# VectorE's order for the last two attention units, and TensorE's output blocks around their transposes

**Trace summary.** One profiled execution on the slowest core, in us unless ns is written; L12 is line 12 of the kernel. 1 busy time (PEld: TensorE's weight loads), 2 busy tenths in 40 slices (PEclk: granted clock), 3 DMA queues, 4 the chain that ended last, 5 costly groups with the idle time before them and its releaser, 6 DMA issues.

```text
span 1523.0 us, 23786 instructions
## 1 busy us (share of the span) xinstructions
PE 1464.4 (96%) x9390; PEld 1211.1 (80%) x9390; DVE 864.5 (57%) x1256; ACT 611.0 (40%) x768; POOL 515.9 (34%) x380
## 2 busy tenths in 40 slices
PE   6999998999999999999999999999999999999999
PEld 5887877898888888889776898888888897777667
DVE  7777777477656660155576676556620273565741
ACT  3555563353232222136555342232221355554541
POOL 3000004205545554532211244545453533422222
PEclk9999999999999999999999999999999999999999
DMA  8412121503232223232202113232323222321111
GB/s 226 123 71 71 70 80 43 212 2 111 84 108 91 102 85 123 96 111 84 83 29 83 56 56 111 83 110 83 110 83 110 97 84 83 116 82 70 70 56 56
DMA packets 22592, 137.24 MB, mean 90 GB/s; under 512 B 2488, under 2 KB 4840, under 8 KB 7280
## 3 DMA queue, kind: packets, MB, share of 16 engines
q1 hardware_dynamic: 17280, 124.79, 23.1%
q10 hardware_dynamic: 5232, 11.32, 3.0%
HBM read 131.89 MB, written 4.21 MB: 89 GB/s over the span
## 4 chain that ended last, share of the span: by engine, by line
issue 41%; PE 38%; POOL 15%; DVE 3%; ACT 1%; DVEq 1%; DMA 0%; ACTq 0%; POOLq 0%; SPq 0%
PE pair L482 12%; PE pair L483 11%; PE pair L484 11%; POOL WL L446 8%; POOL WL L455 6%; PE pair L1070 1%; PE pair L1057 1%; PE pair L989 1%; PE pair L1047 1%; ACT WH L1177 1%; DMA RAW<-stream 0%; DVE PL L2189 0%; DVE SY L1843 0%; DVE SS L1850 0%; DVEq L1874 0%
## 5 line engine op out<-in xcount | busy, mean ns | idle before, releaser
L446 POOL TENSOR_TENSOR WL<-RAW,WH 128x512 fp32r<-128x512 f32 x240 | 327.5, 1397 | 490.8 <-ACT WH L1177 490.8
L482 PE MATMUL pair<-AH,WH 128*128 128x512 f32 (+1 forms) x1240 | 474.2, 382 | 14.6 <-POOL WL L446 11.6
L483 PE MATMUL pair<-AL,WH 128*128 128x512 f32 (+1 forms) x1240 | 463.1, 373 | 0.0
L484 PE MATMUL pair<-AH,WL 128*128 128x512 f32 (+1 forms) x1240 | 463.1, 373 | 0.0
L1177 ACT ACTIVATE WH<-RAW 128x2048 fp32r<-128x2048 f32 x108 | 206.5, 1913 | 468.9 <-PE pair L484 455.3
L455 POOL TENSOR_TENSOR WL<-RAW,WH 128x512 fp32r<-128x512 f32 x136 | 188.2, 1415 | 497.6 <-ACT WH L1177 497.6
L482 PEld LDWEIGHTS pair<-AH,WH 128*128 128x128 f32 x1240 | 233.7, 188 | 63.4 <-POOL WL L446 12.0
L484 PEld LDWEIGHTS pair<-AH,WL 128*128 128x128 f32 x1240 | 233.6, 188 | 42.3
L483 PEld LDWEIGHTS pair<-AL,WH 128*128 128x128 f32 x1240 | 233.8, 189 | 40.5 <-issue 1.9
L1990 DVE TENSOR_SCALAR CA<-pair,PAR 128x512 f32<-128x512 f32 x88 | 67.3, 805 | 146.6 <-PE pair L484 143.7
L482 PE MATMUL pair<-GH,WH 128*128 (+2 forms) x416 | 149.5, 359 | 0.1
(11 more groups left out here) (247 smaller groups left out, 1892.9 us busy)
## 6 DMA issues: line engine op xcount, KB each, us to landing
RAW<-stream SPq DMA_DIRECT2D x115, 1024.0 KB, 4.9
H<-x_t SPq DMA_DIRECT2D x3, 1024.0 KB, 9.1
bias_rows<-ROWS ACTq DMA_DIRECT2D x1, 2048.0 KB, 24.5
BIAS<-bias_rows ACTq DMA_DIRECT2D x1, 2048.0 KB, 7.8
FBC<-forget_rows ACTq DMA_DIRECT2D x4, 512.0 KB, 3.7
out<-H ACTq DMA_DIRECT2D x8, 256.0 KB, 2.0
H<-x_t SPq DMA_DIRECT2D x2, 512.0 KB, 6.8
CON<-consts ACTq DMA_DIRECT2D x1, 513.5 KB, 4.4
```

Of the source, the lines that this page charges most:

```text
L446: pool.tensor_tensor(WL[w][:, part], RAW[raw][:, part], WH[w][:, part].bitcast(F32), ALU.subtract).then_inc(w_lo, 1)
L482: pe.matmul(out_, wh, xh, start=start, stop=False, skip_group_check=shared)
L483: pe.matmul(out_, wh, xl, start=False, stop=False, skip_group_check=shared)
L484: return pe.matmul(out_, wl, xh, start=False, stop=stop, skip_group_check=shared)
```

**Starting point.**

| what | value |
|---|---|
| median of 3 runs | 1528.21 us (1528.11 to 1528.39) |
| the profiled execution's own time | 1524.92 us |
| its span | 1523.0 us |
| TensorE matmuls busy | 1464.4 us, 96% of the span |
| VectorE busy | 864.5 us, 57% |
| ScalarE busy | 611.0 us, 40% |
| GpSimd busy | 515.9 us, 34% |
| granted TensorE clock, mean | 0.994 of full speed |

**Reference program.**

```python
def fox_attention(q, k, v, logf):      # 8 heads, 512 tokens, query blocks of 128
    ...
        logits = jnp.einsum('bhqd,bhkd->bhqk', qi, k) * scale
        logits = logits + Fi[..., None] - F[:, :, None, :]
        logits = jnp.where(causal, logits, -1e30)
        p = jax.nn.softmax(logits, axis=-1)
        return jnp.einsum('bhqk,bhkd->bhqd', p, v)
...
        mixed = jnp.concatenate([y_a * jax.nn.silu(g_a),
                                 y_b * jax.nn.silu(g_b),
                                 y_m * jax.nn.silu(g_m)], axis=-1)
        x = x + jnp.einsum('bse,ed->bsd', mixed, w_out[l])
```

**Modification.** VectorE makes the weights of unit 18 before the logits of unit 19 instead of after them. On TensorE, output blocks 2 and 3 of pair 0 are moved ahead of the transposes of unit 19, behind blocks 0 and 1 and the second pool map. Blocks 0 and 1 of pair 1 stay behind the weighing of unit 18. No instruction is added or removed but for the place of the waits.

```diff
                     pe.wait_ge(o_ready, 18)
                     mixed_out(0, (0, 1))
                     pool_map(1)
-                if u == 19:
-                    pe.wait_ge(o_ready, 20)
-                    mixed_out(1, (0, 1))
-            pe.wait_ge(l_ready, U_LAST + 20)
-            mixed_out(0, (2, 3))
+                    pe.wait_ge(l_ready, U_LAST + 20)
+                    mixed_out(0, (2, 3))
+            pe.wait_ge(o_ready, 20)
+            mixed_out(1, (0, 1))
             weigh(19)
             mixed_out(0, (4, 5))
             mixed_out(1, (2, 3))
...
             logits(0)
             for i in range(20):
-                if i + 1 < 20:
+                if i + 1 < 19:
                     logits(i + 1)
                 if ends_pair(i - 2):
                     take(i - 2)
                 weights(i)
+                if i + 1 == 19:
+                    logits(19)
                 if ends_pair(i - 2):
                     mix(i - 2)
```

**Estimate beforehand.** TensorE was taken to bound the end of the last attention, except for a 3.06 us idle hole. The terms -1.7 + 0.3 = -1.4 us gave 1526.8 us, range 1525.9 to 1528.0.

**After the run.** The kernel needs nearly the same time, 0.22% less.

The changed kernel takes 1522.91 us (median of 15 runs, 1520.46 to 1525.55). The kernel before, timed in 15 runs, has a median of 1526.72 us (1525.23 to 1528.92). The ratio is 0.9978, with a 95% interval of 0.9971 to 0.9985: 3.4 us faster (0.0022 x 1526.7; 2.3 to 4.4 us). The forecast was 1.4 us.

The account below looks back on a forecast made before the run.

Parts of the forecast that it names:

- the wait could be closed by doing the weights of unit 18 first: Ahead of unit 18's transposes: VectorE's weights run while it waits for unit 19's scores; transposes start some 2.7 us earlier.
- the gate's SiLU then ends the next wait: At the first output block: TensorE waits until about 1468.35 for the second SiLU; block started at 1470.07, 1.7 us won.
- two more output blocks ahead of the last transposes keep this: Before unit 19's transposes: two more blocks with the pool map fill TensorE until about 1474.6 us; no new wait opens.
- a wait of about 0.7 us for VectorE's weights of unit 19: Before unit 19's transposes: with only one pair of output blocks ahead, TensorE would have waited about 0.7 us.
- The term of 0.3 us for one more switch on TensorE: On TensorE, going from output blocks to transposes: one more switch costs about 0.3 us.
- no matmul is removed, and everything behind follows TensorE: Behind the moved output blocks: the matmuls stay the same and all later work follows TensorE; sum -1.4 us.
- The chance of 0.93 for "within 0.2%": Whole kernel: time within 0.2% of before, chance 0.93; faster by over 0.2% had 0.05.
- The feared other side: Early weights delay unit 19's logits and extra TensorE switches cost more than is won: 1528.6 us; slower by over 0.2%, 0.02.

**Why the prediction was wrong.**

**The main cause.** The change takes away an idle wait of TensorE, 3.06 us ahead of the transposes of unit 18, and that wait cost more than time in which nothing ran. Of the measured 3.4 us (interval 2.3 to 4.4), 1.75 us are plain order: from the scores to the weighing of unit 19 the trace has 16.39 us instead of 18.14. The rest, about 1.6 us (3.4 - 1.75), goes with the clock: in two of three traces of kernels with this wait the granted clock was halved to 1.2 GHz in it or just behind it, and the work there ran slowly. Filling the wait of the kernel before with useless matmuls, and changing nothing else, took it from 1528.19 to 1523.49 us (ratio 0.9975, interval 0.9965 to 0.9985), although between the scores and the weighing of unit 19 none of its real work starts earlier than in the kernel before at full clock.

**That the wait could be closed by doing the weights of unit 18 first: right.** Forecast was a start of the transposes some 2.7 us earlier; measured against the scores of unit 19 it is 2.65 us (5.14 to 2.49). The logits of unit 19 were not delayed.

**That the gate's SiLU then ends the next wait, so that 1.7 us are kept at the first output block: right.** It starts 4.80 instead of 6.54 us behind the scores, 1.74 us earlier, after a wait of 0.86 us for the SiLU.

**That two more output blocks ahead of the last transposes keep this: right, but mostly for another reason than the one given.** With VectorE's reorder alone the stretch from the scores to the weighing of unit 19 is 17.81 us, against 16.39 with both and 18.14 before. The old order of TensorE would have left 0.33 of 1.75 us. The forecast expected a wait of about 0.7 us for VectorE's weights of unit 19 there; that one is about 0.3 us, and the larger one, which the forecast did not name, is 1.03 us for GpSimd's low halves at the first block of pair 1. TensorE's new order alone is worth nothing (ratio 0.9999, interval 0.9991 to 1.0008).

**The term of 0.3 us for one more switch on TensorE: wrong in size, it is about 0.** In the trace of before, 0.32 us lie between the start of the last output matmul and that of the weighing behind it (1481.35 to 1481.67), but 0.23 us of that is what one output matmul takes in any case. From the first output block to the weighing of unit 19 it is 11.60 us before (1481.67 - 1470.07) and 11.59 after (1478.87 - 1467.28). The local sum is then -1.75, not -1.4 us.

**The step that failed: "no matmul is removed, and everything behind follows TensorE", so that idle time is worth its length and the clock has no term in the sum.** The one trace of before has a clock of 1.00 behind the wait, and the sum took that for all executions. Two of three profiled executions of kernels with this wait show the half clock there. They lost 1.52 us (19.66 - 18.14) and 2.56 us (20.70 - 18.14), the third nothing. That is 1.4 us in the mean of three, which fits the 1.6 us that were missing, as far as three traces can tell. None of the four traces with a wait of 0.41 us or less there shows it. The runs' mean clocks go the same way, with 0.997 or more in 1 of 75 runs with the wait and in 27 of 46 without, though a mean also counts the falls at other waits. The Trainium skill, page "TensorE: Matmul & The Clock Gate", section "What's actually happening", says that a monitor in the hardware sets the clock by how busy the array has lately been; these traces agree, with 0.63 of the clock over the 7.72 us behind the wait in the worse case.

**The absolute time** missed by 3.9 us (1526.8 against 1522.91): 1.5 us because the base was the first three runs of the kernel before, 1528.21 us, where 15 runs gave 1526.72, and most of the rest as above. The chance of 0.93 for "within 0.2%" was far too high: the ratio of 0.9978 lies just outside, and its interval (0.9971 to 0.9985) reaches to both sides of that bound. The feared other side, slower through late logits and switches, did not show in any term.

**What stays open.** How much a half-clock stretch at this wait costs in the mean of many runs was not measured, only in three traces. The 1.6 us are what is left after a subtraction, and part of them can lie elsewhere: the clock is also halved at another wait of 2.8 to 2.9 us near 1260 us, which all these kernels have, in 4 of 8 traces. The two traces of before and after differ by 1.12 us behind that one. The same may be in the gain of the filled kernel, whose median fell further (4.7 us) than any one fall at the filled wait that was traced (2.56 us): 17 of 19 runs beside it of the kernel before have a mean clock of 0.994 or less, and 2 of its own 9. Whether closing the late wait has anything to do with how often the clock falls at the earlier one is not shown. Nor is it settled why the clock does not fall in every execution, or how short a wait is harmless. Length alone does not tell: the clock was halved at a wait of 1.8 us near 50 us in 6 of 8 traces, and at three waits of 2.2 to 2.3 us in 2 of 24. With a wait of 2.16 us put back into the changed kernel its single trace shows no fall there, and its time (ratio 0.9981, interval 0.9972 to 0.9990) is not clear of that of the changed kernel.

**What to carry to other kernels.**

A wait of some microseconds on an otherwise dense TensorE can cost its length plus a half-clock stretch behind it, here up to 2.56 us more, and one trace without such a stretch doesn't rule it out. Look at the mean granted clock of all runs, and in several traces at the windows around every wait of 2 us and more, since the mean does not say which wait it was. To find out what part of a gain is order and what is clock, fill the wait with matmuls into a free bank; if the kernel gets faster though none of its real work moves forward in the full-clock traces, the gain is not one of order, and the granted clocks show whether it is the clock's. When one engine's work is moved ahead, check the next releasers too: here the reorder of VectorE alone ran into GpSimd's low halves 1.03 us later, and it took TensorE's new order to keep what was won.

**What the runs showed of the hardware.**

- Doing useless work was faster than waiting: three more products (six matmul instructions) in the 3.06 us wait gave a ratio of 0.9975 (0.9965 to 0.9985).
- The clock can fall within the wait itself: 0.89 granted in the 5.15 us from the scores of unit 19 to the transposes, then 0.63 for 7.72 us. In another execution with this wait it fell only behind it (0.78 over the 7.72 us from the transposes on), and in a third it stayed at 1.00.
- In eight traces, behind the first 12 us, each half-clock stretch lies at an idle wait of TensorE of 1.8 us or more: in 8 of 8 at a wait of 5.4 us, in 4 of 8 at one of 2.8 to 2.9 us, in 2 of 24 at waits of 2.2 to 2.3 us, in 1 of 8 at one of 1.9 us, but in 6 of 8 at one of 1.8 us.
- A further switch of kind on TensorE cost nothing that can be read. Of the kernel before:
```profile
1472.98 1.02 PE L1079 MATMUL pair<-PD,WP 128*128 128x512 f32 x2
1473.84 1.03 PE L1057 MATMUL pair<-CON,PL 128*128 128x128 f32 x8
...
1475.88 0.50 PE L482 MATMUL pair<-OH,WH 128*128 128x512 f32 x1
```
and of the kernel after:
```profile
1470.18 1.02 PE L1079 MATMUL pair<-PD,WP 128*128 128x512 f32 x2
...
1475.88 0.50 PE L482 MATMUL pair<-OH,WH 128*128 128x512 f32 x1
```
Twelve output matmuls between the pool map and the transposes of unit 19 lengthen the way from the one to the other by 2.80 us (0.86 us before, 1472.98 to 1473.84; 3.66 after, 1470.18 to 1473.84). Taken out of the row of output blocks they shorten that one by as much (5.79 us before, 1475.88 to 1481.67; 2.99 after, 1475.88 to 1478.87).
